# A two-layer hybrid decoder trunk on eight cores: opening, tile seam, sample states and end in another order

## The edit

Four places are edited.

- Opening: the matmuls of tile 0 wait for each pair of weight slices on its own and not for all eight ahead; `h_rsum(1)` goes between the sixth and seventh product of the first v; on VectorE `gla_alow(3)` goes ahead of `cast_A(7)`, and `setup_ws(0)` ahead of `gla_scan(3)`.
- Seam between opening and loop: the steps of tiles 1 to 4 are in another order, with `gla_out(2)` inside iteration 4.
- Sample states: two states are computed together. State `bq` now is sequence `bq // 2 + 8 * (bq % 2)`, so that the two of a pair lie in unlike 32-row groups; their eight matmuls alternate between the two, over four banks. The reads are split from the products.
- End: the y products of tile 15 go behind the mix of tile 16. The last tile's squares go to another buffer, its values are multiplied by the final norm's gain on GpSimd, VectorE does two 512-column products in place of eight, and its store is in two halves on two queues.

```diff
...
     ry_pe, frs_act, yo_dve = sem("ry_pe"), sem("frs_act"), sem("yo_dve")
+    xg_pool, y_last = sem("xg_pool"), sem("y_last")
     lnr_pool = sem("lnr_pool")
...
         return banks[b]
+
+    def sample_of(bq):
+        return bq // 2 + 8 * (bq % 2)
 
...
     def _(pe):
-        def rows(ps, hT, w3):
-            for kt in range(8):
+        def rows(ps, hT, w3, fetched=None, span=range(8)):
+            for kt in span:
+                if fetched is not None and kt % 2 == 0:
+                    pe.wait_ge(*casted_A(4 * fetched + kt // 2))
                 done = pe.matmul(ps[:, 0:512], lhsT=hT[:, kt, :], rhs=w3[:, kt, :], start=(kt == 0), stop=(kt == 7))
...
 
-        def columns(ps, hT, w3):
+        def columns(ps, hT, w3, fetched=None):
             for n in range(4):
                 for kt in range(8):
+                    if fetched is not None and n == 0 and kt % 2 == 0:
+                        pe.wait_ge(*casted_A(4 * fetched + kt // 2))
                     done = pe.matmul(ps[:, n * 128:(n + 1) * 128], lhsT=w3[:, kt, n * 128:(n + 1) * 128], rhs=hT[:, kt, :],
...
             ps = fresh(pe, "v", (t, j))
-            if t == 0:
-                weights_A(j)
-            rows(ps, hT_buf(t), w_in_A[2 + j]).then_inc(v_pe[j], 1)
+            if t == 0 and j == 0:
+                rows(ps, hT_buf(0), w_in_A[2], 0, range(6))
+                h_rsum(1)
+                rows(ps, hT_buf(0), w_in_A[2], 0, range(6, 8)).then_inc(v_pe[0], 1)
+                return
+            rows(ps, hT_buf(t), w_in_A[2 + j], j if t == 0 else None).then_inc(v_pe[j], 1)
 
...
             ps = fresh(pe, "g", (t, j))
-            if t == 0:
-                weights_A(4 + j)
-            rows(ps, hT_buf(t), w_in_A[4 + j]).then_inc(g_pe[j], 1)
+            rows(ps, hT_buf(t), w_in_A[4 + j], 4 + j if t == 0 else None).then_inc(g_pe[j], 1)
 
...
             ps = fresh(pe, "q", t)
-            if t == 0:
-                weights_A(2)
-            columns(ps, hT_buf(t), w_q).then_inc(q_pe, 1)
+            columns(ps, hT_buf(t), w_q, 2 if t == 0 else None).then_inc(q_pe, 1)
 
...
             ps = fresh(pe, "k", t)
-            if t == 0:
-                weights_A(3)
-            columns(ps, hT_buf(t), w_k).then_inc(k_pe, 1)
+            columns(ps, hT_buf(t), w_k, 3 if t == 0 else None).then_inc(k_pe, 1)
 
...
 
-        def sample_state(bq):
-            r = slice(32 * (bq // 4), 32 * (bq // 4) + 32)
-            ps = [fresh(pe, "Ss", (bq, 0)), fresh(pe, "Ss", (bq, 1))]
+        def sample_states(bq):
+            ps = [fresh(pe, "Ss", (bq + i // 2, i % 2)) for i in range(4)]
             if bq == 0:
...
             for h in range(4):
-                done = pe.matmul(ps[h // 2][:, (h % 2) * 256:(h % 2) * 256 + 256],
-                                 lhsT=kdm4[r, bq % 4, h * 128:(h + 1) * 128], rhs=vbf_s[r, hsl(h)],
-                                 start=(h % 2 == 0), stop=True, skip_group_check=True)
-            done.then_inc(Ss_pe, 1)
+                for i in range(2):
+                    n = sample_of(bq + i)
+                    r = slice(32 * (n // 4), 32 * (n // 4) + 32)
+                    done = pe.matmul(ps[2 * i + h // 2][:, (h % 2) * 256:(h % 2) * 256 + 256],
+                                     lhsT=kdm4[r, n % 4, h * 128:(h + 1) * 128], rhs=vbf_s[r, hsl(h)],
+                                     start=(h % 2 == 0), stop=True, skip_group_check=True)
+                    if h == 3:
+                        done.then_inc(Ss_pe, 1)
+
+        def sample_read(bq):
+            n = sample_of(bq)
             ps = fresh(pe, "oTs", bq)
...
                 done = pe.matmul(ps[:, b * 8:b * 8 + 8], lhsT=Sb_bf[bq % 2][:, b // 2, (b % 2) * 128:(b % 2) * 128 + 128],
-                                 rhs=qTt_s[:, b // 2, 8 * bq:8 * bq + 8], start=True, stop=True)
+                                 rhs=qTt_s[:, b // 2, 8 * n:8 * n + 8], start=True, stop=True)
             done.then_inc(oS_pe, 1)
...
                         pe.wait_ge(sqy_act, 2 * t + k // 4 + 1)
-                    done = pe.matmul(ps[:, 0:128], lhsT=onesD, rhs=sqy[:, k * 128:(k + 1) * 128], start=(k == 0), stop=(k == 7))
+                    done = pe.matmul(ps[:, 0:128], lhsT=onesD, rhs=sqh[:, k * 128:(k + 1) * 128], start=(k == 0), stop=(k == 7))
                 done.then_inc(ry_pe, 1)
...
         gla_gate_up(0)
-        h_rsum(1)
         gla_v(0, 0)
...
         gla_v(4, 0)
-        gla_v(4, 1)
-        gla_gate_up(4)
         gla_scores(3)
         gla_kdec(3)
+        gla_gate_up(4)
+        gla_v(4, 1)
         gla_o(2)
         gla_ogT(1)
+        gla_S(3)
         gla_out(1, 0)
         gla_out(1, 1)
+        gla_ogT(2)
         gla_o(3)
-        gla_S(3)
-        gla_ogT(2)
-        gla_out(2, 0)
-        gla_out(2, 1)
         for s in range(NPRO, NT):
...
             gla_g(s, 1)
+            if s == NPRO:
+                gla_out(2, 0)
+                gla_out(2, 1)
             if not by_dma(s - 1):
...
             if S0 <= s < S1:
-                sample_state(2 * (s - S0))
+                sample_states(2 * (s - S0))
+                sample_read(2 * (s - S0))
             gla_q(s)
             if S0 <= s < S1:
-                sample_state(2 * (s - S0) + 1)
+                sample_read(2 * (s - S0) + 1)
             if s == S1:
...
         gla_out(NT - 1, 1)
-        for s in range(1, NT + 2):
-            if s - 1 < NT:
-                mlp_mix(s - 1)
-            if s < NT:
-                mlp_v(s, 0)
-                mlp_v(s, 1)
+        for s in range(1, NT):
+            mlp_mix(s - 1)
+            mlp_v(s, 0)
+            mlp_v(s, 1)
             if s + 1 < NT:
...
                 y_rsum(s - 2)
-            if s < NT:
-                mlp_g(s, 0)
-            if s - 1 < NT:
+            mlp_g(s, 0)
+            if s < NT - 1:
                 mlp_y(s - 1, 0)
-            if s < NT:
-                mlp_g(s, 1)
-            if s - 1 < NT:
+            mlp_g(s, 1)
+            if s < NT - 1:
                 mlp_y(s - 1, 1)
-            if s < NT:
-                mlp_u(s, 0)
-                mlp_u(s, 1)
+            mlp_u(s, 0)
+            mlp_u(s, 1)
+        mlp_mix(NT - 1)
+        for t in (NT - 2, NT - 1):
+            mlp_y(t, 0)
+            mlp_y(t, 1)
+        y_rsum(NT - 2)
+        y_rsum(NT - 1)
 
...
                 sp.wait_ge(Sb_out[bq % NSB], 16 * (bq // NSB))
-            sp.dma_start(out=stage_blk[:, bq % NSB, :], in_=st_d[bq]).then_inc(Sb_in[bq % NSB], 16)
+            sp.dma_start(out=stage_blk[:, bq % NSB, :], in_=st_d[sample_of(bq)]).then_inc(Sb_in[bq % NSB], 16)
 
...
             sp.wait_ge(Ss_dve, 4 * bq + 4)
-            sp.dma_start(out=sts_d[bq], in_=stage_blk[:, bq % NSB, :]).then_inc(Sb_out[bq % NSB], 16)
+            sp.dma_start(out=sts_d[sample_of(bq)], in_=stage_blk[:, bq % NSB, :]).then_inc(Sb_out[bq % NSB], 16)
 
...
             sp.wait_ge(yo_dve, t + 1)
-            sp.dma_start(out=y_d[t * 128:(t + 1) * 128, :], in_=flat(yo[t % 2])).then_inc(y_out[t % 2], 16)
+            n = 512 if t == NT - 1 else D
+            sp.dma_start(out=y_d[t * 128:(t + 1) * 128, 0:n], in_=flat(yo[t % 2])[:, 0:n]).then_inc(y_out[t % 2], 16)
         sp.wait_ge(y_out[0], 16 * ((NT + 1) // 2))
         sp.wait_ge(y_out[1], 16 * (NT // 2))
+        sp.wait_ge(y_last, 16)
         sp.wait_ge(vs_out, 16)
...
                 act.wait_ge(ws_dve, 12)
-            act.activation(out=oT_s[:, :, 8 * bq:8 * bq + 8],
+            n = sample_of(bq)
+            act.activation(out=oT_s[:, :, 8 * n:8 * n + 8],
                            in_=banks[bk("oTs", bq)][:, 0:64].rearrange("p (a b) -> p a b", a=8), func=AF.Copy).then_inc(oTs_act, 1)
...
             act.wait_ge(x2_dve, 2 * t + j + 1)
-            if t > 0:
+            if t == NT - 1:
+                act.wait_ge(rsum_pe, NT + t)
+            elif t > 0:
                 act.wait_ge(ry_pe, t)
-            act.activation(out=four(sqy[:, half(j)]), in_=xhalf(xB(t), j), func=AF.Square).then_inc(sqy_act, 1)
+            dst = sqh if t == NT - 1 else sqy
+            act.activation(out=four(dst[:, half(j)]), in_=xhalf(xB(t), j), func=AF.Square).then_inc(sqy_act, 1)
 
...
         exp_table(NT - NPRO + 2)
-        for s in range(1, NT + 2):
+        for s in range(1, NT):
             if s + 1 < NT:
...
                 y_rs(s - 2)
-            if s < NT:
-                mlp_ws(s)
-                mlp_gate(s, 0)
-            if s - 1 < NT:
+            mlp_ws(s)
+            mlp_gate(s, 0)
+            if s < NT - 1:
                 y_square(s - 1, 0)
-            if s < NT:
-                mlp_gate(s, 1)
-            if s - 1 < NT:
+            mlp_gate(s, 1)
+            if s < NT - 1:
                 y_square(s - 1, 1)
-            if s < NT:
-                exp_table(NT - NPRO + 2 + s)
+            exp_table(NT - NPRO + 2 + s)
             if s + 2 < NT:
                 h_square(NT + s + 2)
+        for t in (NT - 2, NT - 1):
+            y_square(t, 0)
```

(79 more changed lines are left out.)

## The program it belongs to

```python
def step(state, inp):                      # GLA, one chunk
    scores = jnp.einsum('bhtd,bhsd,bhtsd->bhts', qi, ki, decay)
    o_intra = jnp.einsum('bhts,bhsv->bhtv', scores, vi)
    o_inter = jnp.einsum('bhtd,bhdv->bhtv', qi * jnp.exp(cum), state)
    new_state = jnp.exp(last[:, :, 0, :])[..., None] * state + jnp.einsum('bhsd,bhsv->bhdv', k_dec, vi)
    return new_state, o_intra + o_inter
...
o = rmsnorm(o, g_onorm).reshape(bsz, t, GLA_VW) * jax.nn.silu(gate);  y = o @ w_out
...
u, v, gate = jnp.split(h @ w_in, 3, axis=-1)               # token-mixing MLP
v = layernorm(v, ln_g, ln_b)
mixed = jnp.einsum('gts,bnsgd->bntgd', ws * tril, vg) + bs
z = u * mixed * jax.nn.silu(gate);  y = z @ w_out
...
x = x + y                                                  # after each layer
return rmsnorm(x, norm_final), new_gla, new_v
```

## Baseline

| | |
|---|---|
| median of 3 runs | 632.25 us (630.72 to 632.67) |
| profiled execution, its own time | 629.4 us |
| its span, slowest core | 627.9 us (all cores 623.4 to 627.9) |
| busy: TensorE, VectorE, ScalarE, GpSimd | 580.6, 423.5, 350.9, 265.9 us |
| 39 to 54 us: TensorE busy, granted clock | 12.41 of 15 us, 0.77 |
| 89 to 107 us: TensorE busy, granted clock | 12.45 of 18 us, 1.00 |
| 107 to 255 us (sample states): TensorE busy | 145.96 of 148 us |
| 590 to 628 us: TensorE busy, granted clock | 26.94 of 38 us, 0.86 |
| last of the chain: y products end, last scaling ends | 618.4 us, 624.5 us |

### Its profile

How to read it: one execution, slowest core, us unless ns; L and a number is a source line. 1 busy time by engine, 2 the same in 40 slices (tenths; PEclk the granted TensorE clock), 3 DMA queues, 4 the chain that set the end, 5 groups by cost and what they waited for, 6 DMA issues and landing times.

```text
span 627.9 us, 20190 instructions; the slowest of 8 cores (623.4 to 627.9 us)
## 1 busy us (share of the span) xinstructions
PE 580.6 (92%) x7334; PEld 460.6 (73%) x7370; DVE 423.5 (67%) x887; ACT 350.9 (56%) x704; POOL 265.9 (42%) x300
## 2 busy tenths in 40 slices
PE   0879887999999999999999899999999999999975
PEld 0437546777666777768777788888888888888875
DVE  3764847677766677574667877777777777777753
ACT  3562566568766667863666535555555555555441
POOL 2462923133132333343455325555555555555540
PEclk9998999999999999999999999999999999999997
DMA  8984645555777776287579940022222222220001
GB/s 236 329 276 154 202 141 195 158 181 171 219 191 221 149 190 163 85 152 152 67 139 216 241 150 36 6 74 79 82 80 81 81 69 71 68 69 37 36 35 68
DMA packets 33840, 83.96 MB, mean 134 GB/s; under 512 B 11344, under 2 KB 11984, under 8 KB 33744
## 3 DMA queue, kind: packets, MB, share of 16 engines
q1 hardware_dynamic: 20256, 71.84, 35.4%
q0 software_dynamic: 4608, 8.39, 9.7%
q10 hardware_dynamic: 8880, 2.44, 3.0%
HBM read 62.22 MB, written 26.74 MB: 142 GB/s over the span
## 4 chain that ended last, share of the span: by engine, by line
PE 82%; DVE 7%; issue 4%; ACT 3%; DMA 2%; ACTq 0%; POOLq 0%; DVEq 0%; POOL 0%
PE ps L427 46%; PE ps L421 24%; DMA main<-waug_rows 2%; PE ps L581 1%; PE ps L473 1%; PE ps L646 1%; ACT main L994 1%; PE ps L545 1%; PE ps L433 1%; PE ps L548 1%; PE ps L555 1%; PE ps L525 1%; PE ps L588 1%; DVE main L1319 1%; DVE main L1431 1%
## 5 line engine op out<-in xcount | busy, mean ns | idle before, releaser
L427 PE MATMUL ps<-main 128*128 128x128 bf16 x5440 | 316.3, 220 | 9.8 <-DVE main L1327 4.0
L427 PEld LDWEIGHTS ps<-main 128*128 128x128 bf16 x5440 | 308.7, 98 | 13.7 <-issue 10.8
L421 PE MATMUL ps<-main 128*128 128x512 bf16 x781 | 183.8, 385 | 3.9 <-issue 1.0
L421 PEld LDWEIGHTS ps<-main 128*128 128x128 bf16 x816 | 78.7, 99 | 86.4 <-issue 6.8
L1599 POOL TENSOR_TENSOR main<-main 128x512 f32<-128x512 f32 (+2 forms) x90 | 75.9, 844 | 61.3 <-ACT main L925 52.7
L1637 POOL TENSOR_TENSOR main<-main 128x512 f32<-128x512 f32 (+2 forms) x48 | 39.4, 820 | 108.2 <-ACT main L1056 103.6
L973 ACT ACTIVATE main<-ps 128x512 bf16<-128x512 f32 x34 | 20.1, 594 | 77.3 <-PE ps L421 76.0
L1611 POOL TENSOR_TENSOR main<-main 128x512 f32<-128x512 f32 x17 | 18.6, 1095 | 92.3 <-DVE main L1256 81.2
L931 ACT ACTIVATE main<-ps,main 128x128 f32<-128x128 f32 x34 | 12.4, 365 | 79.0 <-PE ps L473 77.3
L1417 DVE TENSOR_TENSOR main<-ps,main 128x512 f32<-128x512 f32 x34 | 23.4, 691 | 35.9 <-PE ps L427 35.9
L1256 DVE TENSOR_TENSOR_SCAN main<-main 128x512 f32<-128x512 f32 x17 | 21.4, 1256 | 35.9 <-ACT main L941 35.9
(11 more groups left out here) (116 smaller groups left out, 749.2 us busy)
## 6 DMA issues: line engine op xcount, KB each, us to landing
main<-w_gla SPq DMA_DIRECT2D x32, 512.0 KB, 7.6
main<-x SPq DMA_DIRECT2D x17, 512.0 KB, 6.9
y<-main SPq DMA_DIRECT2D x17, 512.0 KB, 5.3
main<-st SPq DMA_DIRECT2D x16, 512.0 KB, 4.7
x_kept<-main SPq DMA_DIRECT2D x16, 512.0 KB, 5.4
sts<-main SPq DMA_DIRECT2D x16, 512.0 KB, 4.1
main<-w_cmlp POOLq DMA_DIRECT2D x32, 256.0 KB, 8.7
main<-x_kept SPq DMA_DIRECT2D x16, 512.0 KB, 4.7
```

The costliest lines, as they stand in the source:

```text
L421: done = pe.matmul(ps[:, 0:512], lhsT=hT[:, kt, :], rhs=w3[:, kt, :], start=(kt == 0), stop=(kt == 7))
L427: done = pe.matmul(ps[:, n * 128:(n + 1) * 128], lhsT=w3[:, kt, n * 128:(n + 1) * 128], rhs=hT[:, kt, :], start=(kt == 0), stop=(kt == 7))
```

## Forecast, written ahead of the run

TensorE was taken to bound the kernel, busy 580.6 of 627.9 us. Terms of 4, 3.5, 2 and 6.1 us sum to 15.6 us, shortened for late weight casts: 632.25 - 14.75 = 617.5 us, range 611.5 to 624.5.

## Timing with the edit

New time over old: 0.9893, so faster.

The changed kernel takes 624.56 us (median of 20 runs, 621.24 to 632.68), the kernel before 632.27 us over as many runs. The ratio of the two is 0.9893, 95% interval 0.9868 to 0.9919: 1.1% faster, and 7 us short of the forecast 617.5 us. Three disturbed runs, one of before (722.93 us) and two of the changed kernel (630.72 and 632.68 us), are left out of the ratio.

What follows compares the result with a forecast made beforehand.

Steps and rivals of the forecast that it cites:

- 4 us in the opening: Opening: the 2.4 us set-up wait and part of 1.7 us before the gate-up products go, with the clock: 4 us.
- 3.5 us in the seam between opening and loop: From 89 to 107 us TensorE waits 5.5 us; S(3), o(3) and tile 4's gates go between: 3.5 us.
- 2 us in the sample states: Eight iterations: pairs of unlike row groups may overlap on TensorE, small waits add 1.0 us: 2 us of at most 4.5.
- 6.1 us at the end: End: tile 15's y products fill the 2.9 us GpSimd wait, last ones take 3.7 us at full clock: 3.5 + 2.6.
- weight casts that arrive late: Taken off the 15.6 us sum, said to shorten it a little, leaving 14.75 us.
- a wait of 0.6 us ahead: End: a 0.6 us wait ahead of the last output product's 2.9 us wait, counted within the 3.5 us.
- the tail behind: After the last products: stays about as long, as scaling moves behind tile 15's 2.2 us and the halved store meets neighbours.
- its risk: Sample iterations: TensorE waits for VectorE's state sums, pairs gain nothing; eight times 2.2 us, 634.3 us; slower by over 0.3%: 0.04.
- the 0.92 for faster: Whole kernel: chance 0.92 of being faster by over 0.3%.

## Looking back

### Why the prediction was right about the end and wrong about the rest

The prediction summed four places: 4 us in the opening, 3.5 us in the seam between opening and loop, 2 us in the sample states and 6.1 us at the end, 15.6 us, of which it took off 0.85 us for weight casts that arrive late; no row and no run prices that term. Measured were 7.7 us by the medians, 632.27 against 624.56 us (ratio 0.9893). Three of its four terms failed. The main cause of the gain is the end, and in it the order: with the end alone changed, the kernel took 623.67 us against 629.73 us (0.9909), with only its order changed 625.39 us (0.9930), and with everything but the end 628.11 us (0.9969). The other three places were not run one by one; what is said of them is read from the traces.

**The end, 6.1 us: right in its mechanism.** The step was to put tile 15's output products (y) behind the mix of tile 16, so that they fill a wait and keep the clock up. Before, TensorE waited 2.9 us for GpSimd's product of mix and u ahead of the last 64 output products, which then ran at the lower clock for most of their 6.26 us. Now tile 15's 64 products fill the wait, 0.36 us of it is left, and the last 64 take 3.73 us. From the first mix to the end the eight cores took 265.2 us on average before and 258.5 after, 6.7 us less. Of the 6.3 us that the end gives alone, the order gives 5.5. The wait and the clock behind it count about alike: 2.5 us each. Two smaller steps were off, and that they cancel is luck: a wait of 0.6 us ahead, for the sums of squares of tile 15, was counted as gone and is still 0.51 us, and the tail behind, put at no change, got 0.8 us shorter by the last scaling in two products after GpSimd's gain and the store in halves.

**The opening, 4 us: the step that failed is that the wait goes away.** TensorE's 2.4 us wait for a spatial set-up (the small products that prepare the token-mixing weights) was to go once VectorE serves the first of them ahead of the fourth scan. It moved. VectorE serves the first spatial set-up earlier, but now has the fourth scan and a weight cast between the first and the second one. VectorE and TensorE of the changed kernel, slowest core:

```profile
39.89 2.71 DVE L1279 TENSOR_TENSOR_SCAN main<-main 128x512 f32<-128x512 f32 x1
42.52 1.19 DVE L1203 TENSOR_TENSOR main<-main 128x1024 bf16<-128x1024 f32 x1
...
43.84 0.27 DVE L1235 COPY main<-ps 8x128 f32<-8x128 f32 x1
```
```profile
39.12 0.46 PE L464 MATMUL ps<-main 8*128 8x128 f32 x2 [0.74 <-DVE main L1235]
...
44.26 0.69 PE L464 MATMUL ps<-main 8*128 8x128 f32 x2 [2.27 <-DVE main L1235]
...
45.80 3.59 PE L427 MATMUL ps<-main 128*128 128x512 bf16 x8
```

The 2.4 us wait for that set-up became 0.74 and 2.27 us, and the clock fell behind the second just as it had behind the first: eight 512-column products in 3.59 us, clock 0.68 from 39 to 54 us where it was 0.77. On six of the eight cores the second wait is 1.7 to 2.5 us, on two 0.8; both waits together are 2.3 us on average over the cores, where the one of before was 2.0. The stretch to the first scores product took 60.5 us on average where it took 60.8. Over all profiled runs the kernels with the old opening took 60.8, 61.1 and 60.0 us and those with the new one 60.5, 58.6, 58.9, 60.0 and 59.3: about 1.2 us of the 4, with a spread as large between executions.

**The seam, 3.5 us: the step that failed is to count the waits without what comes ahead of them.** The forecast had other steps of tiles 3 and 4 put into 5.5 us of waits ahead of the loop, most of them for a copy of transposes. The later waits did shrink, from 4.0 us for the transposes' copy to 0.8. But the new order hands the second v product of tile 4 the PSUM bank of tile 1's o, which VectorE empties only after ScalarE's norm. Before, the same bank went to the transposes of tile 3's keys, which waited 1.5 us for it (first row, core 6). In the changed kernel the wait is 2.9 us, and the clock fell behind it:

```profile
PE ps L433 <- DVE main L1319: 1.5, 1, 1.5
```
```profile
91.50 1.66 DVE L1342 SCALAR_TENSOR_TENSOR main<-ps,main 128x256 bf16<-128x256 f32 x4 [1.11 <-ACT main L1015]
```
```profile
92.52 3.36 PE L427 MATMUL ps<-main 128*128 128x512 bf16 x8 [2.89 <-DVE main L1342]
```

Those eight products take 1.9 us at the full clock. From the first scores product to the first sample product it is 48.2 us before, 48.4 after. How much is the clock's, another kernel with the same seam shows, the one in which both reads of a pair share a PSUM bank and both states a row group: on five of its cores the clock held after the same wait, and there the seam took 46.6 or 46.7 us. The line below is from one of them, core 3; on core 0, where the clock fell, the same products took 3.40 us and the seam 48.2 us.

```profile
88.08 1.89 PE L427 MATMUL ps<-main 128*128 128x512 bf16 x8 [2.89 <-DVE main L1345]
```

So the order is worth 1.5 us of the 3.5 where the clock holds (48.2 less 46.7 us), and the clock took it back on all eight cores of the changed kernel's profile (3.11 to 3.47 us for those eight products).

**The sample states, 2 us: the overlap was right, that TensorE's own time sets the iteration was wrong.** Two states at a time, from unlike groups of 32 rows, were to overlap on TensorE, and the iteration to shorten by it. Eight products of two states take 0.61 us in turns over unlike row groups, against 1.03 us when only the groups are made alike. Yet all but the first iteration take 18.66 us or more before, after, and with like groups; the first alone fell, from 18.28 to 17.84 us. The second state read and k get the PSUM banks of the two gate products and wait for ScalarE's Silus; k starts 1.23 us after these begin in all three kernels. With both reads of a pair in one bank, so one bank less asked for in between, the iteration fell to 18.17 us (18.27 us with like groups). What the forecast named as its risk, that TensorE waits for the state sums on VectorE in each iteration, came as 0.28 us and not as 2.2 us, and lay ahead of this longer wait, so that it cost nothing more. From the first sample product to the first mix the changed kernel took 252.2 us and the kernel before 251.7: the 0.4 us of the first iteration went, and more, to late transposes by DMA and to a lower clock ahead of the MLP.

The measured 624.56 us lies 0.06 us outside the range of 611.5 to 624.5 us and 7 us from the likeliest time; the 0.92 for faster came in, mostly by the end.

### What to carry to other kernels

Where banks are given out in turn, a product waits for whoever had its bank eight requests ago: before counting a saving on TensorE, follow the next bank requests to the engine that empties them, and see which lies on a fixed chain. A wait removed at one product of a series can reappear at the next, if the engine behind it got the same work in another order, as the set-up's did here. And price a wait of 2 to 3 us together with the products behind it: here the lower clock cost as much again as the wait, and filling it at the end gave both back.

### What was not expected of the hardware

- The clock falls after the same wait on some cores and not on others. Some 10 us ahead of the first mix, TensorE waits 2.02 to 2.08 us for the first MLP tile's v on every core of all eight kernels. In the changed kernel with both states of a pair in the same row group, core 0 then took 3.34 us for 32 products, core 2 took 1.95 us:

```profile
350.92 3.34 PE L435 MATMUL ps<-main 128*128 128x128 bf16 x32 [2.03 <-DVE main L1402]
```
```profile
346.54 1.95 PE L435 MATMUL ps<-main 128*128 128x128 bf16 x32 [2.03 <-DVE main L1402]
```

  On all 24 cores of the three kernels with the old opening and seam the clock held there; it fell on 16 of the 40 of the five with the new ones, three of eight in the changed kernel. Why it falls only there is open. From the first sample product to the first mix core 0 took 254.2 us, core 2 251.5. Of these 2.7 us, 1.0 is this clock (from the wait to the first mix it is 11.4 us where the clock fell, 10.4 where it held), and 1.5 is the second sample iteration, 1.3 of it waiting for the DMA that transposes og.
- That wait for the transpose is new as well. On core 1 of the changed kernel the DMA was issued at 127.23 us and the products that need it started at 134.70 us, after 1.75 us of waiting; the median from issue to landing is 4.0 us on that core.
- TensorE can stop for 1.25 to 3.17 us without a semaphore to wait for, at the same product of the program (behind 38 of the 64 output products of tile 15 in layer 0), with the DMA engines full (share 1.02 to 1.23 in the six stops looked at, 0.72 and 0.82 on two cores that did not stop). It did so on nine of 16 cores once the sample iterations were shorter, on one of the changed kernel (1.20 us, behind 34 products) and on none of before. That it waits for its instructions there is a guess; no run tested it.
